# Prompt attention blocks inside the page steps: values and two of three scores joined to the pages' products, the head gate read from another PSUM bank

## What was changed

The scores of a pair's three blocks move from steps 5, 10, 15 to steps 1, 8, 12 of 16, the turns from 8, 13, 18 to 6, 11, 15, and the values from 9, 14, 19 to 8, 12, 16. Steps 8, 12 and 16 have the pages' products. The values and the gate product use the sample score bank that the sample running at that time doesn't use, in place of bank 6; the waits follow the new order. ScalarE's and VectorE's parts stay as far from the scores, turns and values as they were (exponentials one step after the scores, scaling two).

```diff
--- before.py
+++ after.py
@@ -74,9 +74,30 @@
 
 def block_at(t):
 
-    if t % 16 in (5, 10, 15) and 5 <= t < 16 * PAIRS:
-        return 3 * (t // 16) + t % 16 // 5 - 1
+    return block_of(t, (1, 8, 12))
+
+
+def turned_block(t):
+
+    return block_of(t, (6, 11, 15))
+
+
+def valued_block(t):
+
+    return block_of(t, (8, 12, 16))
+
+
+def block_of(t, steps):
+    for x, first in enumerate(steps):
+        j = t - first
+        if j % 16 == 0 and 0 <= j < 16 * PAIRS:
+            return 3 * (j // 16) + x
     return None
+
+
+def block_bank(i):
+
+    return (i // 3 + 1) % 2
 
 
 def parts(i):
@@ -776,6 +797,7 @@
                     pe.wait_ge(qw_ok, b + 1)
 
                     wait(pe, pt_ok, b - 1)
+                    wait(pe, av_ev, min(3 * b, len(BLOCKS)))
                 if x == 2:
 
                     pe.wait_ge(rh_ok, b + 1)
@@ -838,7 +860,8 @@
                 if i == 0:
                     pe.wait_ge(lmx_ok, 1)
                     pe.wait_ge(rs_ev, 8)
-                wait(pe, av_ev, i)
+
+                wait(pe, a0_ok, 2 * i)
                 for x, y, o, n in parts(i)[0]:
                     for k0 in range(0, n, 256):
                         k1 = min(k0 + 256, n)
@@ -857,11 +880,14 @@
             def prompt_values(i):
                 c = BLOCKS[i][0]
                 pe.wait_ge(a0_ok, 2 * i + 2)
+
+                wait(pe, av_ev, i)
+                wait(pe, pt_ok, i // 3)
                 for x, y, o, n in parts(i)[0]:
                     for j in range(y + 1):
                         for e in range(2):
                             hd = slice(e * HD, (e + 1) * HD)
-                            last = mm(BK[6][hd, x * P:(x + 1) * P], VROW[:, j, c * P + e * HD:c * P + (e + 1) * HD],
+                            last = mm(SCB[block_bank(i)][hd, x * P:(x + 1) * P], VROW[:, j, c * P + e * HD:c * P + (e + 1) * HD],
                                       APT[:, e, o + j * P:o + (j + 1) * P], start=(j == 0), stop=(j == y))
                 last.then_inc(av_pe, 1)
 
@@ -938,10 +964,10 @@
                     prob_sums(sample_at(t, sum_step))
                 if sample_at(t, out_step_of) is not None:
                     turn_out(sample_at(t, out_step_of))
-                if block_at(t - 3) is not None:
-                    prompt_turn(block_at(t - 3))
-                if block_at(t - 4) is not None:
-                    prompt_values(block_at(t - 4))
+                if turned_block(t) is not None:
+                    prompt_turn(turned_block(t))
+                if valued_block(t) is not None:
+                    prompt_values(valued_block(t))
                 if block_at(t) is not None:
                     prompt_scores(block_at(t))
                 if t == 87:
@@ -1180,8 +1206,8 @@
                     scale_out(sample_at(t, scale_step))
                 if block_at(t - 1) is not None:
                     prompt_exp(block_at(t - 1))
-                if block_at(t - 3) is not None:
-                    prompt_out(block_at(t - 3))
+                if turned_block(t) is not None:
+                    prompt_out(turned_block(t))
                 if sample_at(t, exp_step) is not None:
                     exponentials(sample_at(t, exp_step))
                 if sample_at(t, probs_step) is not None:
@@ -1500,7 +1526,7 @@
                     dve.wait_ge(pj_ev[0], T_GA + c + 1)
                     dve.wait_ge(pj_ev[1], T_GA + c + 1)
                 g = G[:, GA + c, ys[0] * P:(ys[-1] + 1) * P]
-                dve.tensor_tensor(g, BK[6][:, 0:len(ys) * P], g, ALU.mult).then_inc(av_ev, 1)
+                dve.tensor_tensor(g, SCB[block_bank(i)][:, 0:len(ys) * P], g, ALU.mult).then_inc(av_ev, 1)
 
             def mask_mixing():
                 dve.wait_ge(wst_pe, 1)
@@ -1592,8 +1618,8 @@
                     page_sums(t // 4 - 1)
                 if t == PAGES:
                     page_sums(PAGES // 4 - 1)
-                if block_at(t - 5) is not None:
-                    prompt_gate(block_at(t - 5))
+                if valued_block(t - 1) is not None:
+                    prompt_gate(valued_block(t - 1))
                 if block_at(t - 2) is not None:
                     prompt_norm(block_at(t - 2))
                 if sample_at(t, gate_step) is not None:
```

## The computation

```
q, k, v, g_a, u, v_s, g_b, m_a, m_b = split(rmsnorm(x) @ w_in)          # all branches
s = einsum('qhd,hkd->hqk', q * 64 ** -0.5, k) + table[h, bucket(q_pos - k_pos)]
s = where(k_pos <= q_pos, s, -inf)
p = softmax(s)
attn = einsum('hqk,hkd->qhd', p, v)
y_a = attn * silu(g_a)                                                  # the "gate" of a head pair
out = x + W_o(sig(m_a) * P_a(y_a) + sig(m_b) * P_b(sgu * silu(g_b)))
```

## Baseline

| | |
|---|---|
| time, median of 3 | 530.94 us |
| profiled execution, time / span | 530.39 us / 528.6 us |
| TensorE matmul busy | 513.4 us (97%) |
| VectorE busy | 311.6 us (59%) |
| ScalarE busy | 178.5 us (34%) |
| GpSimd busy | 121.4 us (23%) |
| granted TensorE clock, mean | 0.996 |
| moved by DMA | 112.00 MB, mean 212 GB/s |

### Profiler output for the unedited kernel

The page is one execution under the profiler, slowest core; times in us unless marked ns, Lnnn a source line. Parts: engine busy times, 40 slices in busy tenths (PEclk is TensorE's granted clock), DMA queues, the critical chain, the costliest instruction groups (busy, mean ns, idle before and its releaser), DMA issues.

```text
span 528.6 us, 13838 instructions
## 1 busy us (share of the span) xinstructions
PE 513.4 (97%) x5624; PEld 468.8 (89%) x5624; DVE 311.6 (59%) x686; ACT 178.5 (34%) x389; POOL 121.4 (23%) x108
## 2 busy tenths in 40 slices
PE   7999999999999999999999989999999999999993
PEld 5999999988898998998999989999999989998672
DVE  5724234566865765766934678895652553893524
ACT  6532221233432532433533151321242232352314
POOL 1201111223211322211323216461354100000002
PEclk9999999999999999999999999999999999999998
DMA  8744633378467878777599989859849992360004
GB/s 235 215 160 131 232 125 102 116 237 269 124 210 236 294 245 268 257 247 242 154 321 298 357 255 327 293 165 342 282 159 314 299 353 73 130 239 0 2 10 159
DMA packets 73561, 112.00 MB, mean 212 GB/s; under 512 B 5501, under 2 KB 35338, under 8 KB 73498
## 3 DMA queue, kind: packets, MB, share of 16 engines
q1 hardware_dynamic: 72122, 107.51, 61.8%
q0 software_dynamic: 1232, 3.36, 2.1%
q10 hardware_dynamic: 144, 0.26, 0.1%
HBM read 106.57 MB, written 4.53 MB: 210 GB/s over the span
## 4 chain that ended last, share of the span: by engine, by line
PE 83%; SPq 5%; DMA 4%; DVE 3%; issue 2%; ACT 1%; POOL 0%; POOLq 0%; ACTq 0%; DVEq 0%
PE BK L628 41%; PE BK L648 9%; PE BK L970 8%; PE BK L785 5%; PE BK L799 4%; DMA KRAW<-in_cache_k 3%; PE BK L717 2%; PE BK L847 2%; SPq L551 2%; PE BK L864 2%; PE BK L854 2%; SPq L531 1%; DMA XR<-in_x_prompt 1%; PE BK L900 1%; PE BK L827 1%
## 5 line engine op out<-in xcount | busy, mean ns | idle before, releaser
L628 PE MATMUL BK<-XH,WH 128*128 128x272 f32 x672 | 202.0, 301 | 1.9 <-ACT G L1019 1.9
L628 PE MATMUL BK<-XH,WL 128*128 128x272 f32 x672 | 193.9, 289 | 0.0
L628 PE MATMUL BK<-XL,WH 128*128 128x272 f32 x672 | 193.5, 288 | 0.0
L628 PEld LDWEIGHTS BK<-XH,WH 128*128 128x128 f32 x672 | 126.7, 189 | 12.8 <-issue 11.9
L628 PEld LDWEIGHTS BK<-XL,WH 128*128 128x128 f32 x672 | 126.7, 189 | 0.0
L628 PEld LDWEIGHTS BK<-XH,WL 128*128 128x128 f32 x672 | 126.4, 188 | 0.0
L1742 POOL TENSOR_TENSOR WL<-WRAW,WH 128x1024 fp32r<-128x1024 f32 x32 | 76.7, 2398 | 186.8 <-ACT WH L1019 186.8
L1341 DVE STREAM_TRANSPOSE KT<-KRAW 128x512 f32<-128x512 f32 x128 | 86.5, 696 | 38.4 <-DMA KRAW<-in_cache_k 38.3
L1019 ACT ACTIVATE WH<-WRAW 128x1024 fp32r<-128x1024 f32 x52 | 54.9, 1057 | 15.7 <-PE BK L648 15.6
L1269 DVE TENSOR_TENSOR WL<-WRAW,WH 128x1024 fp32r<-128x1024 f32 x19 | 23.2, 1224 | 36.9 <-ACT WH L1019 36.9
L785 PE MATMUL BK<-KT,QW 128*32 128x128 f32 x1024 | 34.6, 276 | 0.0
(11 more groups left out here) (207 smaller groups left out, 795.8 us busy)
## 6 DMA issues: line engine op xcount, KB each, us to landing
KRAW<-in_cache_k SPq DMA_DIRECT2D x128, 256.0 KB, 4.5
WRAW<-in_w_in SPq DMA_DIRECT2D x21, 1024.0 KB, 7.6
VRAW<-in_cache_v SPq DMA_DIRECT2D x56, 256.0 KB, 4.4
VQT<-in_cache_v SPq DMA_DIRECT2D x28, 256.0 KB, 3.7
VEX<-in_cache_v SPq DMA_DIRECT2D x24, 256.0 KB, 4.3
VGU<-in_cache_v SPq DMA_DIRECT2D x20, 256.0 KB, 3.6
WO<-in_w_o SPq DMA_DIRECT2D x4, 1024.0 KB, 6.2
XR<-in_x_prompt SPq DMA_DIRECT2D x4, 512.0 KB, 5.9
```

Source lines behind the costliest of these rows:

```text
L628: last = mm(BK[h][:, 0:HALF], w[:, n % 2, k, :], x[:, k, cols], start=(i == 0 and w is WH and x is XA), stop=(i == KC - 1 and w is WL))
```

## Expected

TensorE was taken to bound the stretch where the change acts. 7.1 us saved (5.2 grouping, 1.9 waits) against 9.2 us of added stalls gave about 2 us slower: 533.0 us, range 526.5 to 538.0.

## Timing with the edit

The edit cost 1.4% of the run time.

The changed kernel takes 538.66 us (537.69 to 540.94, 4 runs) against 531.11 us (530.84 to 532.49, 4 runs): ratio 1.0141, 95% interval 1.0113 to 1.0170. That is 7.5 us slower. The profiled execution took 539.24 us with a span of 537.5 us; the granted clock was 0.997 (0.996 before), and the DMA moved the same 112.00 MB.

What follows compares the result with a forecast made beforehand.

Steps and rivals of the forecast that it cites:

- The mechanism: On TensorE, fewer interruptions of the projection save 7.1 us, but waits at second and third blocks' turns add 9.2 us.
- The chain doesn't fit behind ten pieces, at eight turns: Second and third blocks: softmax chain of 5.2 and 4.9 us against ten projection pieces, 3.9 us, so TensorE waits.
- The stall's size, 9.2 us: TensorE waits about 1.3 us at second-block and 1.0 at third-block turns, 2.3 per head pair, 9.2 in all.
- The gain of grouping, 5.2 us: Five visits per pair join the page products, saving 1.4 us; one more lone turn costs 0.1; four pairs save 5.2.
- Waits that go away, 1.9 us: Earlier first scores free most of the 1.4 us that turns waited, and some waits of values, about 1.9 together.
- New waits elsewhere: Waits outside the second and third blocks' turns; the forecast's sum had no term for them.
- The way in which it might have been faster: VectorE's queue lets the chain through nearly within 3.9 us, keeping most grouping gain, near 526 us; faster given 0.28.

## Review

### Why the prediction had the right direction and the wrong size

The prediction was 533.0 us, slower by about 2; the time was 538.66 us against 531.11, slower by 7.5, outside the range of 526.5 to 538.0.

The main cause of the slowdown is TensorE's wait at the turns of the second and third block of each pair of heads (a turn transposes a block's probabilities once VectorE has scaled them). Before, ten or more projection pieces and the products of four pages, together 5.9 us and more in the later pairs, lay between a block's scores and its turn. The change puts the scores right behind one group of page products and the turn ahead of the next, and so leaves ten pieces alone, 3.9 us. The softmax chain through VectorE and ScalarE takes 4.9 to 5.6 us from the scores' end to the scaled result. The eight turns waited 10.6 us (the turns of the kernel before 1.4 us), which is 12.3 us between the starts of the matmuls around them.

Three kernels show that this is the cause. One left out the bias, the maximum and the scaling of all but 8 columns, which shortens the chain (and takes some work from VectorE elsewhere), and kept the schedule: it took 530.76 us, 0.2% less than the kernel before. One had the turns two pieces later: 535.01 us, ratio 1.0075, and their waits fell to 4.6 us. One kept the whole computation and had more steps between the scores and the turns of second and third blocks: these eight waits were gone, and it took 533.82 us, ratio 1.0032 in place of 1.0141.

The mechanism was right. What failed is the size of three terms of the forecast's sum: the stalls were put at 9.2 us and cost 12.3; the gain from joining a block's scores and values to the pages' products, so that TensorE leaves the projection less often, was put at 5.2 us and came to 2.8; and new waits elsewhere were put at nothing and came to 2.7 us, 1.6 after a wait for ScalarE had shrunk by 1.1. Each of the three misses made the kernel slower than forecast. Step by step:

- **The chain doesn't fit behind ten pieces, at eight turns: right.** The forecast lengths, 5.2 us for a second block and 4.9 for a third, are close to what was measured, 5.2 to 5.5 and 4.9 to 5.6. The profile before was enough for it. It shows one chain from the scores' end to the scaled result (5.8 us), and the schedule in the diff gives the count of pieces that will cover it.
- **The stall's size, 9.2 us: this term failed, 3.1 us short.** It was put at 1.3 us for a second block and 1.0 us for a third. Measured between matmul starts it was 1.50 to 1.76 us at second blocks and 1.23 to 1.86 us at third ones. Of the difference 1.7 us is restarting: the waits themselves add up to 10.6 us, but each costs 0.2 us more than its idle time, since idle time begins only where the last matmul's modelled end lies. The rest is the chain itself, 0.2 us longer on average, most of it in the first pair, where the two waits were 1.54 and 1.66 us. With the scaling of second and third blocks put ahead of VectorE's other work, third blocks waited 1.02 or 1.03 us in all four pairs, and second blocks 0.43 us where GpSimd was idle. So about 5.8 of the 10.6 us are the chain's own length against the ten pieces, and most of the rest is VectorE's queue. The time did not show it: that kernel took 538.60 us.
- **The gain of grouping, 5.2 us: this term failed, 2.4 us too large.** The forecast took every visit (a stretch in which TensorE leaves the projection for other products) that joins the pages' products to save 0.28 us. The two traces give 0.70 us for the pair that was laid side by side in place of 1.3, 2.8 us in all if the four are alike. A visit doesn't save all its overhead when it joins products of another shape: in the joined visit, from the start of one block's values (210.79 us) to that of the next block's scores (211.59 us) pass 0.80 us for 12 products, as much as when the projection follows them. What is saved is the entry and the slow second matmul behind a visit, not the tail of 0.08 us. That makes about 0.9 us in a pair; where the last 0.2 us went was not looked for.
- **Waits that go away, 1.9 us: right in size, 1.8 us between matmul starts, but not as it was made up.** The forecast counted waits of values among them; the trace before has none. It had two waits at turns, 0.94 us at a first block and 0.49 us at a third. The turns of first blocks, which have five steps now, wait for nothing; the third block's wait is not freed but part of the new stalls, which were counted from zero.
- **New waits elsewhere: put at nothing, without a reason.** The first scores come four steps earlier and wait 0.6 us for VectorE's copy of the last value rows. A projection half waited 1.7 us for a silu product (of a gate) on VectorE, where the first scores' bias and maxima now stand right ahead of the choice of pages in its queue:

```profile
141.64 1.16 DVE L1506 TENSOR_TENSOR BK<-BK,TPH 128x128 f32<-128x128 f32 x4 [1.05 <-PE BK L870]
142.83 1.15 DVE L1510 TENSOR_REDUCE NMX<-BK 128x1 f32<-128x128 f32 x4
...
144.74 0.16 DVE L1458 COPY GS<-BK 128x40 f32<-128x40 f32 x1
...
146.88 1.06 DVE L1477 TENSOR_TENSOR SC<-BK,SEL 128x256 f32<-128x256 f32 x2
...
148.40 0.40 DVE L1421 SCALAR_TENSOR_TENSOR G<-TG,BK 128x272 f32<-128x272 f32 x1
```

VectorE is busy without a break from the bias addition (141.64) to the product that TensorE's next half needs (148.40). No kernel was made for this wait alone, but the others agree: with the bias and the maxima cut to 8 columns it was 0.5 us, and with the scores at their old steps it was not there. Together with 0.4 us more at a gate sum these are 2.7 us. Against them stands a wait for ScalarE that shrank by 1.1 us, from 1.9 to 0.8.

The sum from the two traces is then 12.3 of stalls, less 2.8 of grouping and about 1.8 of old waits, plus 2.7, less 1.1: 9.3 us, against 8.8 us by which the last page scores start later. The forecast set 9.2 us of stalls against 7.1 saved; measured were 12.3 against 4.6. It was the difference of two nearly equal numbers, and so 3.1 us on one, 2.5 on the other and a missing term of 1.6 turned 2 us into 9.

The way in which it might have been faster, the chain passing within the ten pieces, did not happen in any of the eight cases: the shortest wait was 1.03 us. It was not absurd, though. A kernel that joins only the values, with the scores and turns at their old distance, took 528.57 us, ratio 0.9949 (0.9929 to 0.9969), though its trace gives only 0.8 us of that to the joined visits and about 1.2 to waits that differ.

The kernel with more steps between scores and turn is not faster than the kernel before, and its trace nearly adds up to that. Its last page scores start 1.1 us later than in the kernel before: 2.0 us at the turns of first blocks, 1.9 of the silu wait, 0.6 at the first scores and 0.4 more at a gate sum, less the old 1.8 at turns and 0.4 by which the wait for ScalarE shrank, are 2.7 us, and three joined visits in each of four pairs, at the 0.14 us that a visit gave in the changed kernel, give 1.7 of it back.

What stays open: these waits were not taken away one by one, so no run shows that a schedule without them would be faster than the kernel before. Why the wait for ScalarE is 1.9 us in some kernels and 0.4 to 1.5 in others was not tried. And the sizes in the medians are less sure than those in the traces: turning two pieces later gave 5.3 us between the two profiled executions and 3.5 us by the ratios, of four executions each.

### What to carry to other kernels

When work is moved to save the cost of switching on the engine that sets the end, count for each producer and consumer what still lies between them, in pieces of that engine's own work, and set it against the measured length of the chain between, with all that stands in the other engines' queues. A distance counted in steps can deceive: here it stayed at three, and yet 1.9 us of page products no longer lay in it. Some 0.14 us was had from a joined visit, and each turn that had lost this cover cost 1.5 us. A stall costs more than its idle time, here 0.2 us each, so read the distance between the starts of the instructions around it.

### What the runs showed of the hardware that I had not expected

A scaling on VectorE with operands in SBUF (one tensor, a scalar for each partition) does not run beside GpSimd's 128x1024 subtraction. Two scalings of 8 columns took 1.26 us when they began 1.28 us into that subtraction of 2.38 us, where the median of one is 227 ns; two of 384 columns took 1.63 us in place of 0.75 us, begun 1.28 us into one of 2.37 us. Both ended after the subtraction did.

The Trainium skill, page "SBUF — State Buffer", section "SBUF: two separate sides", says that VectorE and GpSimd share one pair of ports as an exclusive lock, held for the whole instruction, for VectorE's two-port modes among others. The rows agree, though no run here shows in which mode the scalings ran: in the changed kernel and in four of those made from it, a first scaling that began well inside such a subtraction ended just after it, 0.03 us at 8 columns, 0.08 to 0.09 at 128 and 0.21 to 0.22 at 384, however long it had to wait. In the changed kernel itself this cost little, some 0.15 us at one of the eight turns. It bears on the schedule: moving the scaling of second blocks ahead in VectorE's queue shortened the turn's wait from 1.28 to 0.43 us where GpSimd was idle, and only from 1.54 to 1.41 and from 1.41 to 1.40 us where its subtraction was under way.

A joined visit keeps the tail between groups of different shape: 12 value products (tiles of 128x64) took 0.80 us up to the next group, whether this was the scores, in the changed kernel, or the projection, in the kernel before.
